# Second block's row norms: squares in halves, transposes accumulated in PSUM, additions on GpSimd, another ring of places

**Profile.** The page is one execution under the profiler, slowest core; times in us unless marked ns, Lnnn a source line. Parts: engine busy times, 40 slices in busy tenths (PEclk is TensorE's granted clock), DMA queues, the critical chain, the costliest instruction groups (busy, mean ns, idle before and its releaser), DMA issues.

```text
span 950.0 us, 12330 instructions; the slowest of 8 cores (936.5 to 950.0 us)
## 1 busy us (share of the span) xinstructions
PE 930.6 (98%) x4714; PEld 789.2 (83%) x4714; DVE 650.0 (68%) x914; ACT 485.8 (51%) x793; POOL 231.5 (24%) x199
## 2 busy tenths in 40 slices
PE   8999999999998999999989999999999999999998
PEld 7999888878886888888868887889887788788886
DVE  5514257383469999999967577747556647988885
ACT  6301112212137999999982353246227545876773
POOL 0302422334312666666440004004022200000000
PEclk8788877899999999999999999999999999988887
DMA  8400101011300000000016521022017437999950
GB/s 262 139 23 23 44 23 45 23 45 44 116 20 1 1 1 2 1 2 1 1 38 229 177 89 50 28 89 67 23 50 227 158 98 245 334 338 323 348 193 23
DMA packets 28714, 93.65 MB, mean 99 GB/s; under 512 B 3248, under 2 KB 6064, under 8 KB 28656
## 3 DMA queue, kind: packets, MB, share of 16 engines
q1 hardware_dynamic: 27008, 89.28, 28.8%
q10 hardware_dynamic: 1648, 3.59, 1.2%
HBM read 92.33 MB, written 0.52 MB: 98 GB/s over the span
## 4 chain that ended last, share of the span: by engine, by line
PE 80%; DVE 9%; ACT 6%; issue 2%; DMA 2%; POOL 1%; ACTq 0%; SPq 0%; DVEq 0%; POOLq 0%
PE psb L467 12%; PE psa L467 11%; PE psb L1720 9%; PE psa L1720 7%; PE psd L1243 6%; PE psc L1212 4%; PE psd L1720 4%; PE psa L1893 2%; PE psb L1893 2%; PE psa L2205 1%; PE psd L2224 1%; ACT pb L1273 1%; PE psb L728 1%; DVE tiny L1361 1%; DVE ptl L1384 1%
## 5 line engine op out<-in xcount | busy, mean ns | idle before, releaser
L1701 DVE TENSOR_TENSOR ul<-uraw,uh 128x1024 fp32r<-128x1024 f32 (+1 forms) x97 | 114.8, 1227 | 24.7 <-ACT uh L1695 24.6
L1695 ACT ACTIVATE uh<-uraw 128x1024 fp32r<-128x1024 f32 (+1 forms) x109 | 107.1, 1035 | 5.7 <-DMA uraw<-blocks 5.6
L1384 DVE TENSOR_TENSOR ptl<-psc,pth 128x512 fp32r<-128x512 f32 x128 | 82.0, 683 | 5.9 <-ACT pth L1287 5.7
L1701 POOL TENSOR_TENSOR ul<-uraw,uh 128x1024 fp32r<-128x1024 f32 (+1 forms) x12 | 31.2, 2608 | 195.5 <-ACT uh L1695 195.5
L1287 ACT ACTIVATE pth<-psc 128x512 fp32r<-128x512 f32 x128 | 69.7, 595 | 13.7 <-PE psc L1212 13.1
L486 POOL TENSOR_TENSOR wh<-wraw,one 128x1024 fp32r<-128x1024 f32 x16 | 30.5, 1909 | 183.7 <-PE psa L467 52.5
L1212 PE MATMUL psc<-sqc,pb 128*128 128x128 f32 x512 | 68.1, 275 | 2.6 <-DVE ptl L1384 2.5
L1212 PEld LDWEIGHTS psc<-sqc,pb 128*128 128x128 f32 x512 | 57.4, 140 | 9.6 <-ACT pth L1287 2.8
L1243 PE MATMUL psd<-pth,vs 128*128 128x512 f32 x128 | 51.7, 404 | 2.3 <-ACT ot L1339 1.3
L1243 PE MATMUL psd<-ptl,vs 128*128 128x512 f32 x128 | 50.3, 393 | 0.0
L489 POOL TENSOR_TENSOR wl<-wraw,wh 128x1024 fp32r<-128x1024 f32 x16 | 40.0, 2502 | 1.3
(11 more groups left out here) (681 smaller groups left out, 2556.5 us busy)
## 6 DMA issues: line engine op xcount, KB each, us to landing
uraw<-blocks SPq DMA_DIRECT2D x102, 512.0 KB, 14.3
wraw<-slabs SPq DMA_DIRECT2D x34, 512.0 KB, 3.6
x<-xT SPq DMA_DIRECT2D x8, 520.0 KB, 11.6
h<-xT SPq DMA_DIRECT2D x8, 512.0 KB, 9.9
uraw<-blocks SPq DMA_DIRECT2D x7, 384.0 KB, 3.1
rmask<-rmask ACTq DMA_DIRECT2D x4, 512.0 KB, 6.0
uraw<-blocks SPq DMA_DIRECT2D x4, 288.0 KB, 2.6
ct<-dft SPq DMA_DIRECT2D x1, 780.0 KB, 6.2
```

The costliest lines, as they stand in the source:

```text
L1384: e.tensor_tensor(PTL[g % 2][:, 4 * h:4 * h + 4, v * P:v * P + P], PS[C][:, h, :].rearrange("p (k q) -> p k q", q=P), PTH[g % 2][:, 4 * h: ...
L1695: e.activation(uh(u)[:, 0:w], URAW[raw_place(u)][:, 0:w], ACT.Copy).then_inc(*acted.up(("unit high", u)))
L1701: e.tensor_tensor(ul(u)[:, 0:w], URAW[raw_place(u)][:, 0:w], uh(u)[:, 0:w], SUB).then_inc(*done.up(("unit low", u)))
```

**Starting point.**

| | before |
|---|---|
| time, median of 3 runs | 953.66 us (952.37 the fastest) |
| profiled execution, its time | 951.87 us |
| its span, slowest core (core 2) | 950.0 us |
| TensorE, VectorE, ScalarE, GpSimd busy | 98%, 68%, 51%, 24% |
| from the start of gate-up to the end of the last down product | 819.83 to 925.44 us |
| granted clock 803-820, 831-870, 925.4-933.2 us | 1.00, 0.81, 0.68 |
| HBM traffic 803-813.1, 813.1-820, 831-870 us | 216, 336, 333 GB/s |
| rounding a unit on ScalarE / its low part on VectorE | 0.97 / 1.15 us |
| 128x512: high part / low part / scaled norm / addition | 0.63 / 0.69 / 0.75 / 0.69 us |
| squares of 128x1024 with the read of the sum, root | 1.03 + 0.19, 0.29 us |
| VectorE's unit work ahead of the last norm | 922.75 to 928.42 us |

**Task.**

```python
def rmsnorm_2(x, w):
    y = x * lax.rsqrt(jnp.mean(x * x, axis=-1, keepdims=True) + EPS)
    return y * w

# second block, one layer, D_MODEL 1024, D_FF 2816
mix = token_mixer(...)                      # ends with concat(ret_out, mla_out) @ w_o
h = h + rmsnorm_2(mix, post_mix_norm)       # first norm boundary (H2)
hn = rmsnorm_2(h, pre_ffn_norm)
ff = (jax.nn.silu(hn @ w_gate) * (hn @ w_up)) @ w_down
h = h + rmsnorm_2(ff, post_ffn_norm)        # second norm boundary (H3)
e = rmsnorm_2(p @ w_ple_proj, ple_norm)
gate = jax.nn.sigmoid(h @ w_ple_gate + b_ple_gate)
out = h + e * gate
```

**Patch.**

- The last product of w_o and of the last down step runs bank by bank, and ScalarE squares each half of the result when its bank is done.
- Old residual rows and the normed rows are transposed into the same PSUM banks, one accumulated on the other; the additions of the rows themselves go to GpSimd.
- High and low parts of the transposed rows are made chunk by chunk, and the first products take their high passes before their low pass.
- The constant products at the boundaries are cut from 8 to 1 and from 5 to none.
- Rounded units get places 27 (w_o) and 0 (late); places 0 and 4 leave the late raw ring. Units are rounded six ahead instead of four; E is copied and squared after the high parts and the root of H2.

```diff
@@ -88,11 +88,11 @@
 HL_EARLY = (124, 132, 140, 148)
 HL_QUERIES = (140, 148, 124, 35, 83)
-HL_W_O = (124, 140, 148, 132, 35)
-HL_LATE = (67, 75, 83, 124, 140, 148, 132)
+HL_W_O = (124, 140, 148, 132, 35, 27)
+HL_LATE = (0, 67, 75, 83, 124, 140, 148, 132)
 RAW_EARLY = (172, 176, 180, 184)
 RAW_W_O = (172, 176, 180, 184, 92, 96, 100, 104)
-RAW_LATE = (16, 20, 164, 168, 0, 4, 8, 12, 172, 176, 180, 184, 92, 96, 100, 104, 156, 160)
+RAW_LATE = (16, 20, 164, 168, 8, 12, 172, 176, 180, 184, 92, 96, 100, 104, 156, 160)
 def hl_place(u):
...
...
                 e.wait_ge(*psum.on(("ret o", RH - 1)))
             if u >= U_FFN and hl_place(u) < 91:
-                e.wait_ge(*psum.on(("mla o", MH_ - 1)))
+                e.wait_ge(*psum.on(("mla o", MH_ - 1) if hl_place(u) >= 16 else ("ret o", RH - 1)))
             w = U_WIDTH[u]
             e.activation(uh(u)[:, 0:w], URAW[raw_place(u)][:, 0:w], ACT.Copy).then_inc(*acted.up(("unit high", u)))
...
         def dve_unit(e, u):
             if not low_by_pool(u):
                 low_part(e, u, vec)
+        def moving_last(e, u, high, low, pair, name):
+            e.wait_ge(*low_done(u))
+            for b in range(2):
+                for y, (tok, wt) in enumerate(((high, uh(u)), (high, ul(u)), (low, uh(u)))):
+                    t = e.matmul(PS[pair][:, b, :], lhsT=tok, rhs=half(wt, b), start=False, stop=y == 2,
+                                 skip_group_check=True)
+                t.then_inc(*psum.up((name, b), *([("unit used", u)] if b else [])))
+        def moving_high_first(e, u0, high, low, out, opened, name, highs, lows):
+            for b in range(2):
+                for kt in range(4 * b, 4 * b + 4):
+                    u, x = u0 + kt // 2, kt % 2
+                    if x == 0:
+                        e.wait_ge(*low_done(u))
+                    if kt in highs:
+                        e.wait_ge(*acted.on(highs[kt]))
+                    for y, wt in enumerate((uh(u), ul(u))):
+                        e.matmul(out, lhsT=high[:, kt, :], rhs=half(wt, x), start=not opened and kt == y == 0, stop=False,
+                                 skip_group_check=True)
+                for kt in range(4 * b, 4 * b + 4):
+                    u, x = u0 + kt // 2, kt % 2
+                    if kt in lows:
+                        e.wait_ge(*vec.on(lows[kt]))
+                    t = e.matmul(out, lhsT=low[:, kt, :], rhs=half(uh(u), x), start=False, stop=kt == KT - 1,
+                                 skip_group_check=True)
+                    if x:
+                        t.then_inc(*psum.up(("unit used", u), *([name] if kt == KT - 1 else [])))
         def moving(e, u, kts, w, high, low, outs, n, total, *names, ready=None):
...
                 if h == MH_ - 3:
                     act_gn_squares(e)
                     act_unit(e, U_W + len(W_EARLY) - 1)
+                if h == MH_ - 2:
+                    act_unit(e, U_W + len(W_EARLY))
+            act_unit(e, U_FFN)
             act_mix_high(e, 0)
-            act_unit(e, U_W + len(W_EARLY))
+            act_unit(e, U_W + len(W_EARLY) + 1)
             act_mix_high(e, 1)
         def act_exp(e, h):
...
                     dve_unit(e, U_W + W_EARLY.index(h))
                 if h == MH_ - 2:
                     dve_unit(e, U_W + len(W_EARLY) - 1)
+                    dve_unit(e, U_W + len(W_EARLY))
             dve_gn_gated(e)
+            dve_unit(e, U_FFN)
             dve_mix_full(e, 0)
             e.wait_ge(*acted.on(("mla exp", MH_ - 1)))
             e.reciprocal(MSUM, MSUM).then_inc(*vec.up("mla r"))
...
             e.tensor_tensor(MIX[:, HALF:D].rearrange("p (h c) -> p h c", c=64),
                             PS[Dp][:, 0, :].rearrange("p (h c) -> p h c", c=64),
                             MSUM.unsqueeze(2).to_broadcast([P, MH_, 64]), MUL).then_inc(*vec.up(("mix", 1)))
-            dve_unit(e, U_W + len(W_EARLY))
+            dve_unit(e, U_W + len(W_EARLY) + 1)
             dve_mix_full(e, 1)
...
             for kt in kts:
                 x = kt // 4
+                if kt == KT - 1:
+                    moving_last(e, U_O + kt, MIXH[:, kt, :], MIXL[:, kt, :], B, "w_o")
+                    break
                 moving(e, U_O + kt, (kt,), D, lambda kt: MIXH[:, kt, :], lambda kt: MIXL[:, kt, :], both_halves(B),
-                       3 * kt, 3 * KT, ("unit used", U_O + kt), *(["w_o"] if kt == KT - 1 else []),
+                       3 * kt, 3 * KT, ("unit used", U_O + kt),
                        ready=None if kt % 4 else (acted.on(("mix high", x)), vec.on(("mix low", x))))
...
             e.wait_ge(*acted.on((name, "sq")))
             e.activation(s, s, ACT.Sqrt, scale=1.0 / D, bias=col("eps")).then_inc(*acted.up((name, "root")))
+        def act_root_halves(e, pair, name, s0, s, done):
+            for b, x in enumerate((s0, s)):
+                e.wait_ge(*psum.on((name, b)))
+                e.activation(half(JUNK, b), PS[pair][:, b, :], ACT.Square, accum_out=x).then_inc(*acted.up((done, "sq", b)))
+                if b == 0:
+                    e.wait_ge(*acted.on((done, "sq", 0)))
+                    e.activation(s0, s0, ACT.Identity, scale=1.0 / D, bias=col("eps")).then_inc(*acted.up((done, "first")))
+            e.wait_ge(*acted.on((done, "sq", 1)))
+            e.activation(s, s, ACT.Sqrt, scale=1.0 / D, bias=s0).then_inc(*acted.up((done, "root")))
         def dve_over(e, s, name):
             e.wait_ge(*acted.on((name, "root")))
             e.reciprocal(s, s).then_inc(*vec.up((name, "r")))
             e.wait_ge(*vec.on((name, "r")))
-        def dve_added_norm(e, pair, s, row, old, new, b, name):
+        def dve_normed(e, pair, s, row, b, name):
             e.scalar_tensor_tensor(out=half(T4, b), in0=PS[pair][:, b, :], scalar=s, in1=half(ROW[row], b), op0=MUL, op1=MUL
                                    ).then_inc(*vec.up((name, "normed", b)))
+        def pool_added(e, old, new, name):
+            for b in range(2):
+                e.wait_ge(*vec.on((name, "normed", b)))
+                e.tensor_tensor(half(new, b), half(old, b), half(T4, b), ADD).then_inc(*pooled.up((name, b)))
+        def pe_turn_old(e, src, pair, b):
+            for m in range(4):
+                e.matmul(PS[pair][:, b, m * P:m * P + P], lhsT=chunk(src, 4 * b + m), rhs=EYE, is_transpose=True,
+                         start=m == 0, stop=False, skip_group_check=True)
+        def pe_turn_normed(e, pair, b, name):
             e.wait_ge(*vec.on((name, "normed", b)))
-            e.tensor_tensor(half(new, b), half(old, b), half(T4, b), ADD).then_inc(*vec.up((name, b)))
-        def pe_turn_half(e, src, pair, b, name):
-            e.wait_ge(*vec.on((name, b)))
             for m in range(4):
-                t = e.transpose(PS[pair][:, b, m * P:m * P + P], chunk(src, 4 * b + m), EYE)
+                t = e.matmul(PS[pair][:, b, m * P:m * P + P], lhsT=chunk(T4, 4 * b + m), rhs=EYE, is_transpose=True,
+                             start=False, stop=True, skip_group_check=True)
             t.then_inc(*psum.up((name, "turned", b)))
-        BESIDE_W_O = tuple(range(U_W + 6, U_FFN + 3))
+        BESIDE_W_O = (*range(U_W + 7, U_FFN), *range(U_FFN + 1, U_FFN + 4))
+        def turned(kt):
+            return PS[Dp][:, kt // 4, (kt % 4) * P:(kt % 4) * P + P]
         def act_ffn_norms(e):
             for u in BESIDE_W_O:
                 act_unit(e, u)
-            act_root(e, both(B), psum.on("w_o"), S_MIX, "mix")
+            act_root_halves(e, B, "w_o", S_MIX0, S_MIX, "mix")
+            for kt in range(KT):
+                if kt % 4 == 0:
+                    e.wait_ge(*psum.on(("h2", "turned", kt // 4)))
+                e.activation(HNH[:, kt, :], turned(kt), ACT.Copy, scale=col("pre_ffn", kt)
+                             ).then_inc(*acted.up(("hn high", kt)))
+            act_unit(e, U_FFN + 4)
+            e.wait_ge(*acted.on(("mix", "root")))
+            act_root(e, H2[:, :], pooled.on(("h2", 1)), S_H2, "h2")
+            act_unit(e, U_FFN + 5)
             e.wait_ge(*psum.on("e"))
             e.activation(E[:, :], both(C), ACT.Copy).then_inc(*acted.up("e"))
+            e.wait_ge(*acted.on(("h2", "root")))
             act_root(e, E[:, :], acted.on("e"), S_E, "e")
-            act_unit(e, U_FFN + 3)
-            for b in range(2):
-                m = slice(4 * b, 4 * b + 4)
-                e.wait_ge(*vec.on(("hn full", b)))
-                e.activation(HNH[:, m, :], HNF[:, m, :], ACT.Copy).then_inc(*acted.up(("hn high", b)))
-            e.wait_ge(*acted.on(("e", "root")))
-            act_root(e, H2[:, :], vec.on(("h2", 1)), S_H2, "h2")
         def dve_ffn_norms(e):
...
                 e.wait_ge(*landed["row " + name].on("all"))
             dve_over(e, S_MIX, "mix")
             for b in range(2):
-                dve_added_norm(e, B, S_MIX, "post_mix", X1, H2, b, "h2")
-            for b in range(2):
-                m = slice(4 * b, 4 * b + 4)
```

(75 more changed lines are left out.)

**Predicted.** The prediction took TensorE to bound the second block. It summed +6.9 us at the first boundary and -3.2 us at the end to +3.7 us, forecasting 957.0 us, between 949.5 and 962.0.

**Outcome.** The edit cost 1.3% of the run time.

The kernel after takes 965.62 us (median of 4 runs, 965.19 to 966.32), before 953.59: ratio 1.0126, 95% interval 1.0111 to 1.014, so 12 us slower. The profiled execution took 966.0 us; its slowest core (core 2 again) has a span of 964.2 us against 950.0.

A forecast was written before the change was run, and what follows sets the result against it.

The forecast's parts named there:

- The rows come late: First norm boundary: four broadcast rows queue behind held units, the last lands near 819.8; gate-up starts near 822, not 819.83.
- ScalarE's queue ahead of the first tanh: From gate-up's start 16.1 us to the first hidden half, near 838, not 831.15; 6.9 us lost, late rows included.
- TensorE's clock: Idle TensorE may run slower, or be granted more clock, for some microseconds: 2 us either way.
- The end boundary: From the bias products to the gate products, 7.8 us before: the gate starts about 3.2 us earlier.
- The new steps of the first norm: At the first boundary they would start gate-up 2.9 us earlier, but SyncE's late rows and ScalarE's queue stand against it.

**Why the prediction was wrong.**

The forecast was 957.0 us, no change at 2%, in a range up to 962.0; the kernel took 965.62 against 953.59. The direction was right, and so were the two mechanisms it named at the first norm boundary: the broadcast rows come late behind SyncE's held loads, and ScalarE's queue delays the first hidden half. The size was off by more than half. What failed is the term for the rows' landing. The late start of w_o was missing, and the clock, called 2 us either way, went about 4 us one way.

The main cause of the 12 us is the place of four broadcast rows in SyncE's queue. Two raw places less make unit U_FFN+6 wait for the low part of a w_o unit, the rows stand behind it, and VectorE, which needs all of them for the first norm, stood idle for 10.9 us. With the rows' loads alone put two units earlier, on a second chip, the stretch from the first w_o product to gate-up fell from 24.9 to 15.4 us and the ratio to before on that chip was 1.0039. A kernel that kept the rows' wait, and filled it with constant products, had 1.0125 there.

Step by step:

- The rows come late. Right in kind, wrong in size, and this is the term that failed. The four rows are loaded behind two units of weights that wait for a raw place. The prediction had the first of these units issued at 808.6 us and the last row landed at 819.8, at 1.6 us a row by the 336 GB/s of a busy stretch; the unit went out at 811.0 and the last row landed at 826.2. Of the 6.4 us, 2.4 are a later issue, as w_o itself started late, and 4.0 a slower landing: 15.2 us from the unit's issue and not 11.2. The queue had stood nearly empty from 796.4 us on (0 to 12 GB/s), and from 811.0 to 826.2 it moved 245 GB/s and not 336. Counted from its own issue the last row took 12.1 us. With nothing ahead of them, it still takes 8.9 us in the kernel before and 9.3 us with the rows put first; behind the two units the first row takes 8.0 us and not 5.5. The Trainium skill says under "Queues, rings and completion order" on the page "DMA: Bandwidth & Descriptors" that descriptors of one ring are consumed in order; by that the two units ahead delay every row, and the 8.0 us against 5.5 agree.
- ScalarE's queue ahead of the first tanh. Right: 16.1 us forecast from the start of gate-up to the first hidden transpose, 15.9 measured, in the kernel after on two chips and in three variants that kept this order, at either clock; 13.4 with E's copy and squares moved back into ScalarE's idle time. Before it was 11.5.
- The mixer's last head. Left out. One more unit in VectorE's queue, whose high part ScalarE makes behind a 1.28 us table load, held the last head's copy back by 2.5 us; TensorE stood idle for 1.6 us, was granted less clock behind it, and w_o started 3.4 us late. With that order alone put back, the stretch from the last head's sum to the first w_o product was 6.5 us again and not 9.9.
- TensorE's clock. Called 2 us either way, it cost about 4 us in the trace of the slowest core, all on one side: 0.7 in the transposes and 2.3 up to the last down product, with a granted clock of 0.50 to 0.61 behind the wait for the rows and behind the wait for the first hidden half, and 1.1 from the first gate product on, where 0.74 was granted against before's 0.81. At the wait for the rows it is small beside the wait itself: on a third chip, which held the full clock, the kernel with this wait filled by 19 constant products took 1.0163 of before and the kernel after 1.0161. Six of the filled kernel's eight cores did the transposes in 1.3 us and not 2.0, with spans of 927.9 to 930.8 us against 926.4 to 930.5. The wait for the first hidden half was not filled, and on the first chip neither was tried. On the second chip the two kernels that kept 9 us of idle had two cores or more at a mean clock of 0.968 or lower in nine of nine executions, two without it in two of eleven; whether the idle time brings that on stays open. The Trainium skill's page "TensorE: Matmul & The Clock Gate", Part 1, has an idle array fall to 1.2 GHz; the granted 0.50 agrees.
- The end boundary. Right: 3.2 us forecast, 3.2 measured (7.8 to 4.6 us).
- The new steps of the first norm. Right: 2.9 us forecast as their gain, 2.6 seen once the rows were there in time (15.4 against 18.0 us). The wait hid them.

Added up on the two traces: 3.7 us forecast, 6.4 more for the rows, 4.1 for the clock, -0.2 for ScalarE make 14.0, against a measured 14.2 us of span. The late start of w_o is within the rows' term, since the rows follow it. (The forecast's own base is a little low: 953.66 and 3.7 make 957.4, not 957.0.)

The three orders do not explain the whole time at the full clock. With the rows put first, E early and the units' order as before, all three together, the way to the first hidden transpose was 36.4 us against before's 36.0 and the kernel after's 51.1 on that (third) chip, but the time was 1.0076 of before. The feed-forward part took 89.1 to 91.2 us on its eight cores and 85.0 on the two cores of the kernel before that were granted 1.00 in it. The two raw places fewer or the rounding six ahead are the candidates that the trace leaves; neither was put back, so this part is not shown.

**What to carry to other kernels.**

When a ring of buffers loses places, write down for every transfer behind the change which buffer it now waits for, and look for transfers of another kind that stand behind it in the same issuing queue: they inherit its wait. Price a small transfer that an engine needs at once by the time from issue to landing that the trace shows for it, with what will stand ahead of it, not by its bytes over the rate. Before moving work that looks free, look whether it fills an idle time, as the copy and squares of E did on ScalarE (2.5 us on the path once moved), or would stand ahead of a copy that another engine needs, as the new unit did on VectorE (3.4 us); an engine that works through its queue in order turns either into a wait.

**What was new about the hardware.**

- An idle time of TensorE of 1.6 us at the last head was followed by products at about half the rate on some cores and not on others, with the same instructions up to there. On the slowest cores the six products behind it took 2.90 us in the kernel after on one chip and 1.63 with the rows put first on another, and w_o started 9.7 and 8.7 us after the last head's sum. Within one execution of the kernel after it was 8.7 us on three cores and 9.7 to 9.9 on five. So a short idle time can cost a microsecond more by chance.
